# Other half-blocks for the attention and norm steps of a hybrid encoder block, and a count of its own for the identity's load

## What was changed

The load of the identity counts on the semaphore of the first two tiles of w_in, the load of b_in on that of the last two; the semaphore `d_bin` goes, and `d_mask` holds only the mask and b_out (`scores` and `biased` wait for its 32). In the windows a number of steps of the tables move by a half-block or more. The z steps, the out stores, the x loads, the y loads and `l_stats` now read tables (`ZQ`, `ZV`, `ZS`, `OS`, `XL`, `YL`, `LS`) that hold the same numbers as the code before; of the named tables only `LN` has a new number (16 for 13).

```diff
+    def win_there(k):
+        return d_win[k // 2], (48, 32, 32, 48)[k // 2]
...
-    FT = (-1, -1, -1, 1)
+    FT = (-1, -2, -1, 1)
...
-    KD = dict(out=0, r1=1, xn=2, sq=5, var=6, tr=3, cp=5, sc=6, mx=7, ex=9, nm=9, pt=10, pc=None, mo=15, r2=16)
+    KD = dict(out=0, r1=1, xn=3, sq=5, var=5, tr=3, cp=1, sc=6, mx=7, ex=9, nm=10, pt=11, pc=None, mo=15, r2=15)
...
-    WN, FSQ, FVR, FXN, FEV = (45, 53, 54, 60), (-4, -8, -6, -4), (-4, -3, -2, -3), (-2, -2, -1, -3), (1, 1, 1, 1)
+    WN, FSQ, FVR, FXN, FEV = (45, 53, 55, 60), (-6, -8, -7, -4), (-4, -3, -2, -3), (-2, -2, -1, -2), (0, 1, 1, 1)
...
-    AW = dict(sc=(2, 3, 5, 6), ex=(3, 4, 6, 7), dx=8, nm=8, pt=10, pc=10, pv=12, po=12, ld=13)
-    AD = dict(sc=(2, 3, 4, 6), ex=(3, 4, 5, 7), dx=8, nm=8, pt=9, pc=None, pv=14, po=14, ld=15)
+    LS, LN, YL = (4, 12, 20, 28), (5, 16, 21, 29), (0, 2, 8, 16)
+    ZQ, ZV, ZS, OS, XL = (0, 2, 4, 6), (1, 3, 5, 7), (2, 4, 6, 8), (3, 5, 7, 9), (6, 8, 10, 12)
+    AW = dict(sc=(2, 3, 5, 6), ex=(3, 4, 6, 7), dx=8, nm=8, pt=10, pc=10, pv=12, po=12, ld=14)
+    AD = dict(sc=(2, 3, 4, 6), ex=(3, 4, 5, 7), dx=8, nm=8, pt=8, pc=None, pv=14, po=15, ld=15)
...
         def a_trans(n):
...
-            wpe.wait_ge(d_mask, 48)
+            wpe.wait_ge(d_win[0], 48)
...
         def a_proj(n, bk, c0, w):
...
-                wpe.wait_ge(d_win[k // 2], 32)
+                wpe.wait_ge(*win_there(k))
...
         def a_qkv(n):
...
-            wpe.wait_ge(d_bin, 16)
+            wpe.wait_ge(*win_there(7))
...
-            wpe.wait_ge(d_mask, 48)
+            wpe.wait_ge(d_mask, 32)
...
-        pool.dma_start(out=ident[:], in_=ident_d).then_inc(d_mask, 16)
+        pool.dma_start(out=ident[:], in_=ident_d).then_inc(d_win[0], 16)
...
-        pool.dma_start(out=bpad[0:1, :], in_=b_in_d.unsqueeze(0)).then_inc(d_bin, 16)
+        pool.dma_start(out=bpad[0:1, :], in_=b_in_d.unsqueeze(0)).then_inc(d_win[3], 16)
```

More of the change, by code:

```diff
@@ L206, in build_program @@
     PmT = view(197.625, BF16, KC, P)
-    d_wdw, d_mask, d_vec, d_bin, d_bdw = (
-        sem(n) for n in ("d_wdw", "d_mask", "d_vec", "d_bin", "d_bdw"))
+    d_wdw, d_mask, d_vec, d_bdw = (
+        sem(n) for n in ("d_wdw", "d_mask", "d_vec", "d_bdw"))
     d_win = [sem("d_win%d" % k) for k in range(KC // 2)]
@@ L1007, in act_program @@
                     th(w, hb // 2)
-                if w > 0 and hb in (0, 2, 4, 6):
-                    z_square(4 * w - 4 + hb // 2)
+                if w > 0 and hb in ZQ:
+                    z_square(4 * w - 4 + ZQ.index(hb))
                 for n, k in win_chain(w, hb):
@@ L1156, in biased @@
             xa = xr[n % NXR]
-            wdve.wait_ge(d_mask, 48)
+            wdve.wait_ge(d_mask, 32)
             wdve.wait_ge(d_xr[n % NXR], 16 * (n // NXR + 1))
@@ L1365, in dve_program @@
                         variance(st_f[n % 2], f_sq, n, f_var)
-                if w > 0 and hb in (1, 3, 5, 7):
-                    n = 4 * w - 4 + hb // 2
+                if w > 0 and hb in ZV:
+                    n = 4 * w - 4 + ZV.index(hb)
                     variance(st_z[n % 2], z_sq, n, z_var)
-                if w > 0 and hb in (2, 4, 6, 8):
-                    z_scaled(4 * w - 4 + hb // 2 - 1)
+                if w > 0 and hb in ZS:
+                    z_scaled(4 * w - 4 + ZS.index(hb))
                 if w + 2 < NG:
[L1372 to L1375, removed]
+                    if hb in LS:
+                        l_stats(w + 2, LS.index(hb))
+                    if hb in LN:
+                        l_norm(w + 2, LN.index(hb))
                     if hb in LG:
@@ L1474, in pool_program @@
                         f_power(n)
[L1475 to L1478, removed]
+                if w > 0 and hb in ZV:
+                    z_power(4 * w - 4 + ZV.index(hb))
+                if w + 2 < NG and hb in LS:
+                    l_power(w + 2, LS.index(hb))
         for t in range(4):
@@ L1679, in sp_program @@
                         qkv_load(n + 2)
[L1680 to L1683, removed]
+                if w > 0 and hb in OS:
+                    out_store(4 * w - 4 + OS.index(hb))
+                if w > 0 and hb in XL:
+                    n = 4 * w + 5 + XL.index(hb)
                     if n < NB:
                         xr_load(n)
-                if w + 2 < NG and hb in (0, 2, 8, 16):
-                    y_load(w + 2, (0, 2, 8, 16).index(hb))
+                if w + 2 < NG and hb in YL:
+                    y_load(w + 2, YL.index(hb))
         for t in range(4):
```

## What the kernel has to compute

```python
h = rms_norm(x, g_mix);  u = h @ w_in + b_in          # (8, 4096, 1024) -> 1792 columns
u_glu, q, k, v = split(u)
y_conv = silu(layer_norm(depthwise_conv31(glu(u_glu))))
y_attn = windowed_gqa_with_sink(rope(q), rope(k), v)  # 128-query blocks against 3 key blocks
x = x + concat(y_conv, y_attn) @ w_out + b_out
x = x + memory_cross_attention(rms_norm(x, g_mem_q), rms_norm(mem, g_mem_kv))  # 4 heads, 256 keys
x = x + (silu(h2 @ w_gate) * (h2 @ w_up)) @ w_down    # h2 = rms_norm(x, g_ffn), width 2816
out = rms_norm(x, g_final)
```

## The kernel as it stood

| | before |
|---|---|
| time, median of 3 runs | 1889.87 us (1883.59 to 2081.36) |
| profiled execution: its own time / span of its slowest core | 1894.8 us / 1893.7 us |
| spans of the 8 cores | 1876.5 to 1893.7 us |
| TensorE busy | 1747.9 us, 92% of the span |
| VectorE busy | 1179.3 us, 62% |
| ScalarE busy | 728.3 us, 38% |
| chain of work that ended last, TensorE's share | 67% |
| the same chain, share of the load of b_out | 2% |

### Its profile

How to read it: one execution, slowest core, us unless ns; L and a number is a source line. 1 busy time by engine, 2 the same in 40 slices (tenths; PEclk the granted TensorE clock), 3 DMA queues, 4 the chain that set the end, 5 groups by cost and what they waited for, 6 DMA issues and landing times.

```text
span 1893.7 us, 29882 instructions; the slowest of 8 cores (1876.5 to 1893.7 us)
## 1 busy us (share of the span) xinstructions
PE 1747.9 (92%) x9384; PEld 869.9 (46%) x9384; DVE 1179.3 (62%) x2623; ACT 728.3 (38%) x1588; POOL 115.5 (6%) x210
## 2 busy tenths in 40 slices
PE   5999997756789999999999999999999999999998
PEld 3555555643344554444444444444444444444443
DVE  6566665547656656775777577667755785764442
ACT  6444442234544443243434333442333343432211
POOL 2000000001000000000000000000000000000000
PEclk9999997578899999999999999999999999999999
DMA  9668763777108987746754585558457655755642
GB/s 202 123 165 207 165 148 125 255 228 179 61 6 205 187 188 215 233 117 161 220 163 135 165 228 140 152 144 252 139 133 183 201 142 142 222 141 143 211 151 106
DMA packets 226136, 316.44 MB, mean 167 GB/s; under 512 B 154982, under 2 KB 189336, under 8 KB 206647
## 3 DMA queue, kind: packets, MB, share of 16 engines
q1 hardware_dynamic: 220527, 281.45, 50.1%
q0 software_dynamic: 4736, 31.86, 11.0%
q10 hardware_dynamic: 720, 1.23, 0.2%
HBM read 254.77 MB, written 65.10 MB: 169 GB/s over the span
## 4 chain that ended last, share of the span: by engine, by line
PE 67%; DMA 14%; DVE 9%; issue 4%; SPq 3%; ACT 2%; POOL 1%; DVEq 0%; ACTq 0%; POOLq 0%
PE pair L712 13%; PE pair L696 11%; PE pair L685 11%; PE pair L436 10%; PE pair L574 5%; PE pair L591 4%; DMA arena<-arena 4%; DMA arena<-x 2%; DVE small L1113 2%; PE pair L552 2%; DMA bout<-b_out 2%; PE pair L554 2%; DMA out<-arena 2%; DMA arena<-s_y 2%; PE pair L530 2%
## 5 line engine op out<-in xcount | busy, mean ns | idle before, releaser
L696 PE MATMUL pair<-arena 128*128 128x512 bf16 x1408 | 336.8, 382 | 0.0
L685 PE MATMUL pair<-arena 128*128 128x512 bf16 x1408 | 333.0, 379 | 0.0
L712 PE MATMUL pair<-arena 128*128 128x512 bf16 x1408 | 320.0, 380 | 8.5 <-DVE arena L1265 8.4
L831 ACT ACTIVATE arena<-pair,small 128x384 bf16<-128x384 f32 (+1 forms) x256 | 144.5, 569 | 190.9 <-DVE small L1117 190.7
L436 PE MATMUL pair<-arena 128*128 128x512 bf16 (+1 forms) x1024 | 216.9, 357 | 0.0
L712 PEld LDWEIGHTS pair<-arena 128*128 128x128 bf16 x1408 | 137.4, 98 | 170.9 <-issue 13.3
L1163 DVE TENSOR_TENSOR arena<-pair,arena 128x512 f32<-128x512 f32 x192 | 128.0, 688 | 139.0 <-PE pair L554 69.7
L685 PEld LDWEIGHTS pair<-arena 128*128 128x128 bf16 x1408 | 136.9, 98 | 162.4 <-issue 3.8
L696 PEld LDWEIGHTS pair<-arena 128*128 128x128 bf16 x1408 | 137.9, 99 | 159.7 <-issue 5.4
L947 ACT ACTIVATE arena<-pair 128x512 f32<-128x512 f32 x176 | 104.9, 596 | 245.5 <-PE pair L685 231.9
L1388 POOL TENSOR_TENSOR small<-small 128x1 f32<-128x1 f32 x162 | 90.0, 557 | 1710.3 <-DVE small L1035 866.5
(11 more groups left out here) (119 smaller groups left out, 1930.6 us busy)
## 6 DMA issues: line engine op xcount, KB each, us to landing
arena<-s_gu SPq DMA_DIRECT2D x77, 1024.0 KB, 5.5
arena<-x SPq DMA_DIRECT2D x64, 512.0 KB, 7.9
arena<-s_wd SPq DMA_DIRECT2D x28, 1024.0 KB, 4.9
out<-arena SPq DMA_DIRECT2D x32, 512.0 KB, 7.2
arena<-w_gate_up POOLq DMA_DIRECT2D x11, 1024.0 KB, 11.7
s_gu<-arena SPq DMA_DIRECT2D x11, 1024.0 KB, 9.6
arena<-s_wd SPq DMA_DIRECT2D x14, 768.0 KB, 4.6
s_y<-arena SPq DMA_DIRECT2D x4, 2058.0 KB
```

Of the source, the lines that this page charges most:

```text
L685: i = pe.matmul(bank[2 * (c % 2)][:], w4[:, 0, k, (c % 2) * P:(c % 2 + 1) * P], hTf[:, k, :], start=(k == 0), stop=(k == KC - 1))
L696: i = pe.matmul(bank[2 * (c % 2) + 1][:], w4[:, 1, k, (c % 2) * P:(c % 2 + 1) * P], hTf[:, k, :], start=(k == 0), stop=(k == KC - 1))
L712: i = pe.matmul(bank[t][:], actT[:, c, t * P:(t + 1) * P], w3[:, c - c0, :], start=(c == 0), stop=(c == NFC - 1))
L831: act.activation(Pt[:, hh, 0:w1], at["sc", n, pp, h2][:, 0:w1], AF.Exp, bias=a[:, 1, hh:hh + 1], scale=0.125, accum_out=a[:, 2, hh:hh + 1] ...
```

## Forecast, written ahead of the run

The prediction took TensorE to bound the kernel where the change acts, idle on named releasers for only 34.4 of 1,330 us from 560 us on. Its terms, 3 + 8 - 4 = 7 us, gave 1,883 us, range 1,867 to 1,895.

## On the chip

New time over old: 1.0047, so close to no change.

| | after |
|---|---|
| time, median of 5 runs | 1898.91 us (before, beside it: 1889.04 us) |
| ratio to the kernel before | 1.0047, 95% interval 1.0031 to 1.0064 |
| profiled execution: its own time / span of its slowest core | 1895.69 us / 1894.7 us |
| first gate matmul, mean of the 8 cores | 538.2 us (before 546.0) |
| from there to the last down matmul, mean of the 8 cores | 1339.5 us (before 1330.0) |

The kernel became slower by 0.47%, some 9 us. The profiled execution of before was, at 1894.8 us, slower than the median of its runs, so the two pages look closer than the times are; ratios come from the times, and the pages tell where time went.

A forecast was written before the change was run, and what follows sets the result against it.

The forecast's parts named there:

- a cost of 4 us on VectorE: Mixers: the second residual addition stands in its own matmuls' half-block, so VectorE waits and the products come later; 4 us against.
- the turn of the probabilities too (at the 5.5): Mixers: the turn goes a half-block earlier, aimed at 5.5 us of idle TensorE on transposed probabilities; half comes back.
- The start: Before the projections: b_out leaves the transposes' wait; 2.6 us between landings, up to 2 us for transposes and eviction; about 3 us.
- the residual addition: Mixers: the second residual addition goes one half-block earlier, aimed at 11.7 us of idle TensorE; half comes back.
- The hope for the stretch at half clock: At the start, behind the gap without a matmul: the earlier transposes may spare a little of the half-clock stretch; no size given.
- The strongest way to the other side: Mixers: VectorE's wait for the addition's matmuls costs 24 late tiles 1.7 us each, 41 us: 1,931 us; slower by over 2%, chance 0.03.

## Looking back

### Why the prediction was wrong

The prediction forecast a gain of 7 us (1,883 us, at most 1,895); the kernel became slower by 0.47%, 1898.91 us. It summed a gain of 3 us at the start, a gain of 8 us in the channel mixers from two steps moved a half-block earlier, and a cost of 4 us on VectorE.

**The main cause.** It is the DMA queue of SyncE, which the prediction did not follow. The turn of the windowed attention's probabilities (`p_turn`, a DMA transpose) was moved a half-block earlier, but it waits for VectorE's normalisation and so is issued at the same moment as before: in the window read on core 4, 13.17 us behind the loads of the mixer's weights in both traces. SyncE works its list in order: before, it issued the next load of convolution rows (`y load`) in that wait; after, it stands still at the turn, and the y loads, 7.14 us of SyncE in that window, fall between it and the transpose for the memory attention (`m_turn`). TensorE's second matmuls of the memory attention (`m_out`) then wait for that transpose, 19.2 us per core where there was no such wait before.

With the turn's half-block put back alone the kernel took 1887.55 us, ratio 0.9992 instead of 1.0047, and these waits were 4.4 us. With all half-blocks as changed and only the y load issued ahead of the turns it took 1888.07 us, ratio 0.9988, with 5.1 us of these waits: the order does it, and not the half-block. With the turn moved alone in the kernel before, the same waits appeared (9.3 us per core), and the stretch from the first gate matmul to the last down matmul grew by 11 to 16 us on the three cores read. That `m_turn` stands a half-block later in the change made the wait larger (8.4 us with it put back alone), but then other waits took its place, and the time hardly moved (ratio 1.0029).

**The step of the prediction that failed** is "the turn of the probabilities too (at the 5.5)": it counted the turn's earlier place as a gain, half of the 5.5 us that the second matmuls of the windowed attention (`pv`) wait for it, and put nothing against it. An earlier place in the list was taken for an earlier issue, and what the place pushes back was not looked at. The waits of `pv` fell from 3.0 to 0.9 us per core, but hardly by the move itself: with it alone in the kernel before they were 1.8 us on cores 0 to 2, and 2.0 without it. The price was the 19.2 us at `m_out`. The trace of before shows that the move could not help: on core 4, 22 of the turn's 23 issues waited for the normalisation, 115.3 us in all, so the turn was already waiting when its place came.

**The second cause** was not in the prediction at all. One layer norm (`l_norm`) moved from half-block 13 to 16 in VectorE's list, and the y load of half-block 16 waits for it. With the turn alone put back SyncE waited for it six times, 51.3 us in all on core 4, with the turn behind it (before once, 10.7 us). With this put back as well as the turn the kernel took 1880.18 us, ratio 0.9950 with an interval of 0.9931 to 0.9968; the stretch from the first gate matmul on fell from 1330.6 to 1324.2 us. The start and the residual addition, each run alone, gave 0.9964 and 0.9973, as a product 0.9937, which lies in that interval. So the turn and the `l_norm` account for the loss within the noise; the other moved half-blocks were not run one by one, and what they are worth together lies within that interval.

**The residual addition** moved a half-block earlier: right in mechanism. The kernel before with this step alone took 1884.73 us, ratio 0.9973, some 5 us. Together with the cost put against it the prediction had allowed less: half of 11.7 us, minus 4. VectorE did wait for the addition's own matmuls, as feared (47.1 us on core 4 instead of 14.0), but the cost did not come where it was put: the waits of the down matmuls on the products of gate and up are 8.3 to 8.5 us per core in every one of these kernels. What came back was a longer wait of the attention's score matmuls for ScalarE's exponentials (7.0 to 10.4 us), the next thing they need.

**The start** (the identity's load no longer counted with that of b_out): right in mechanism, its size put too low. Forecast 3 us; the new counts of the loads alone gave 0.9964, some 7 us (0.9940 to 0.9987, 2 to 11 us), with the first gate matmul 5.6 us earlier. The forecast's 2.6 us is not the distance of the two landings but the difference of two durations, each from its own issue; b_out is issued 0.50 us behind b_in, so on that core the landings lie 3.1 us apart. As the mean of the cores the last load that the projection waits for landed 2.1 us earlier (45.7 us for 47.7). The transposes and their eviction, put at up to 2 us, stood with 2.70 us behind the last landing before (47.35 to 50.05 us on core 7). The first projection matmul starts 4.0 us earlier; how the rest arises between there and the first gate matmul no run isolates. The hope for the stretch at half clock did not come true: the granted clock behind the gap was 0.50 before and after.

**The strongest way to the other side** was the right side with the wrong cause: VectorE waiting for the matmuls of its own half-block, 1.7 us for each of 24 tiles, 41 us in all. VectorE did wait (80.0 us behind `m_out` on core 4, before 14.0), but no TensorE wait on products followed, and the same move alone made the kernel faster. That the slower time fell on this side is no merit of that step.

**The clock** made the long wait that was read dearer. The 4.66 us wait was followed by 8 matmuls in 3.57 us instead of 1.89, at a granted clock of 0.50. The Trainium skill, "TensorE: Matmul & The Clock Gate", Part 1, says that the array's clock has two levels, 1.2 and 2.4 GHz, and that an idle array falls to the lower one; the trace agrees, with 0.50 behind this wait and 1.00 a few microseconds later. The mean clock from 560 to 1840 us is 0.99 before and after on core 4, so the clock does not tell the two kernels apart as a whole.

### What to carry to other kernels

A place in an engine's list is not a moment in time: a step that already waits for something, as the turn did for the normalisation, gains nothing when it is put earlier, but it holds what stands behind it in the list, and here that was the loads which used to fill its wait. Before moving such a step, look at what ended its wait in the trace, and at which issues of several microseconds would change sides with it and whom they delay. When a change has many parts, run the ones with a named gain alone: here two parts were worth 0.4% and 0.3%, and two others took it all back and 0.5% more.

### What the runs showed of the hardware

An issue on SyncE's queue is not short as such. A pair of y pieces held SyncE for 5.93 us at half-block 0 and for 0.98 us a little later in the same window before the change; after it, the two pieces of the first pair took 0.39 and 5.80 us. The memory attention's transpose, with a median of 1.25 us on core 4, held SyncE for 7.11 us once, right behind y loads. What sets this was not isolated: whether these microseconds are work of the queue or a wait for room in it, no run here tells.

The Trainium skill, "DMA: Bandwidth & Descriptors", Rules for kernel authors, says that spreading DMAs over several issuing engines brings no bandwidth and only saves issue time. Issue time on SyncE is what stood ahead of the late transpose here, 7.14 us in the window that was read; no run shows the rule itself, as a y load issued from another engine was not tried.
